# Window attention beside four projections: scores of two chunks issued together, one output bank, one projection bank emptied in mid-slot

## What was changed

The four score banks are 0 to 3, the transposes use 4 and 5, the attention output has bank 6 alone, and all projection tiles use bank 7. Both window score pairs are issued in slot 0 of a step and the context pair in slot 1. The filler pieces per step are 8 (4 around slot 0, none in slot 1, 4 around slot 2), so that a projection tile always ends just before the attention work of slot 0 or slot 2. VectorE and ScalarE do their projection work before the transposed tiles of the slot (`fill_first`); on VectorE this is after `logit` and `gate_out`. The output projection's banks are renumbered.

```diff
+                        slot.scores = [p for p in range(NP) if (scores_at or at)[p] == x]
...
-                return banks[:, O_BANK + k % 2, 256 * kv:256 * kv + 256]
+                return banks[:, O_BANK + k % o_banks, 256 * kv:256 * kv + 256]
...
-                    if x == 0 and gate and k >= 2:
-                        pe.wait_ge(added, k - 1)
+                    if x == 0 and gate and k >= o_banks:
+                        pe.wait_ge(added, k - o_banks + 1)
...
-                    if slot.pair is not None:
-                        scores(slot.k, slot.pair)
+                    for p in slot.scores:
+                        scores(slot.k, p)
...
# VectorE, after logit and gate_out, before the low parts
+                    if fill_first:
+                        fill.upto(half(i))
                     for tile in slot.turns:
                         low(*tile)
...
# ScalarE, after the exponentials, before shift and the high parts
+                    if fill_first:
+                        fill.upto(half(i))
...
# projections on TensorE
-                            if k == 0 and y:
-                                pe.wait_ge(S[BRANCH[y - 1] + "_drained"], 2 * i + ti + 1)
+                            if k == 0 and ti:
+                                pe.wait_ge(S[v + "_drained"], 2 * i + 1)
+                            elif k == 0 and y:
+                                pe.wait_ge(S[BRANCH[y - 1] + "_drained"], 2 * i + 2)
                             elif k == 0 and i:
-                                pe.wait_ge(S["cg_drained"], 2 * i - 1 + ti)
+                                pe.wait_ge(S["cg_drained"], 2 * i)
-                            f, m = mm3(pe, bank(6 + ti), ...)
+                            f, m = mm3(pe, bank(7), ...)
...
# the four readers of the projections: bank(6 + ti) becomes bank(7)
...
-        SLOTS2 = (2 * NB + 2) * 3
+        def pace2(i):
+
+            return min(8 * (i // 3) + (2, 2, 6)[i % 3], ALL_PIECES)
...
-                        lambda i: ALL_PIECES * (i + 1) // (SLOTS2 - 3),
+                        pace2,
...
-                        chain_max=True, waits=[(S["q_lo"], 10)], out_lows=win_o_lo, vz_free=(S["q_lo"], 10))
+                        chain_max=True, waits=[(S["q_lo"], 10)], out_lows=win_o_lo, vz_free=(S["q_lo"], 10),
+                        rings=(4, 4, 6, (4, 5, 6)), o_banks=1, scores_at=(0, 0, 1), fill_first=True)
...
-        HALF_BANKS, HALF_SPREAD = (1, 2), (4, 3)
+        HALF_BANKS, HALF_SPREAD = (1, 2), (4, 6)
...
-            return (0 if ti else 6) + v % 2
+            return (0 if ti else 2) + v % 2
```

More of the change, by code:

```diff
@@ L87, in __init__ @@
         self.k, self.x = k, x
-        self.pair, self.turns, self.exps, self.sums, self.fill = None, [], range(0), False, 0
+        self.pair, self.scores, self.turns, self.exps, self.sums, self.fill = None, [], [], range(0), False, 0
 class Filler:
@@ L881, in mixed_attention @@
                             pT, vsrc, vblocks, bulk, pace, gate=None, chain_max=False, zeroed=None, waits=(), out_lows=None,
-                            q_ready=None, factor=lambda st: 1.0, rings=(2, 2, 4, (2, 3, 4)), vz_free=None):
+                            q_ready=None, factor=lambda st: 1.0, rings=(2, 2, 4, (2, 3, 4)), vz_free=None, o_banks=2, scores_at=None,
+                            fill_first=False):
             T_RING = 2
@@ L918, in mixed_attention @@
                         slot.pair = at.index(x)
+                    if k < N:
+                        slot.scores = [p for p in range(NP) if (scores_at or at)[p] == x]
                     if k >= 2:
@@ L3324, in branch_pe @@
                                 pe.wait_ge(weights_split, u + 1)
-                            if k == 0 and y:
-                                pe.wait_ge(S[BRANCH[y - 1] + "_drained"], 2 * i + ti + 1)
+                            if k == 0 and ti:
+                                pe.wait_ge(S[v + "_drained"], 2 * i + 1)
+                            elif k == 0 and y:
+                                pe.wait_ge(S[BRANCH[y - 1] + "_drained"], 2 * i + 2)
                             elif k == 0 and i:
-                                pe.wait_ge(S["cg_drained"], 2 * i - 1 + ti)
+                                pe.wait_ge(S["cg_drained"], 2 * i)
                             w = slice(k * P, k * P + P)
-                            f, m = mm3(pe, bank(6 + ti), wH[:, u % R, w], wL[:, u % R, w], w2H[ti][:, k, :], w2L[ti][:, k, :], k == 0, k == KC - 1)
+                            f, m = mm3(pe, bank(7), wH[:, u % R, w], wL[:, u % R, w], w2H[ti][:, k, :], w2L[ti][:, k, :], k == 0, k == KC - 1)
                             if ti == 0 and k == 0:
@@ L3342, in branch_act @@
                         act.wait_ge(S["c_v"], i)
-                    act.copy(prod[:, 1 + TN * ti:1 + TN * ti + TN], bank(6 + ti)).then_inc(S["cc_drained"], 1)
+                    act.copy(prod[:, 1 + TN * ti:1 + TN * ti + TN], bank(7)).then_inc(S["cc_drained"], 1)
                     if ti == 0:
@@ L3356, in branch_act @@
                     act.wait_ge(S["c_step"], 3 * i + 3)
-                    act.activation(prod[:, 1 + TN * ti:1 + TN * ti + TN], bank(6 + ti), ACT.Silu).then_inc(S["cg_drained"], 1)
+                    act.activation(prod[:, 1 + TN * ti:1 + TN * ti + TN], bank(7), ACT.Silu).then_inc(S["cg_drained"], 1)
                 if i < LAST:
@@ L3380, in branch_dve @@
                     dve.wait_ge(S["cc_drained"], 2 * i + ti + 1)
-                    dve.tensor_tensor(half, bank(6 + ti), half, ALU.mult).then_inc(S["cx_drained"], 1)
+                    dve.tensor_tensor(half, bank(7), half, ALU.mult).then_inc(S["cx_drained"], 1)
                 split_lo(dve, O0 + 13 + 4 * i)
@@ L3397, in branch_dve @@
                     dve.wait_ge(S["cb_done"], 2 * i + ti + 1)
-                    dve.tensor_tensor(c[:, TN * ti:TN * ti + TN], bank(6 + ti), c[:, TN * ti:TN * ti + TN], ALU.mult)\
+                    dve.tensor_tensor(c[:, TN * ti:TN * ti + TN], bank(7), c[:, TN * ti:TN * ti + TN], ALU.mult)\
                         .then_inc(S["cb_drained"], 1)
```

## What the kernel has to compute

```python
cb, cc, cx, cg, q, k, v, ag = _split(h @ w_in, ...)
# attention: 8 query heads, 2 kv heads, head size 64, blocks of 128 tokens,
# 3 blocks of keys around the query block plus 256 context keys, a sink per head
att = window_attention(rope(q), rope(k), v, k_c, v_c, sink)
y_c = cb * dwconv3(cc * cx) * silu(cg)      # width 512
y_d = att * silu(ag)                        # width 512
x = x + gate * (concat([y_c, y_d]) @ w_out)
```

## The kernel as it stood

| what | value |
|---|---|
| median of three runs | 1994.61 us |
| the profiled execution's own time, its span | 1989.52 us, 1987.7 us |
| TensorE busy over the span | 1940.0 us (98%) |
| VectorE, ScalarE, GpSimd busy | 75%, 46%, 16% |
| stretch 1700 to 1740 us (steady attention): TensorE busy | 40.00 of 40.00 us |
| same stretch: VectorE, ScalarE, GpSimd busy | 30.28, 22.19, 11.90 us |
| stretch 1870 to 1890 us (the last steps): TensorE busy | 8.95 and 7.70 us of 10 |
| one score reduction of 128 x 256 on VectorE (line 1108) | 0.47 us |
| two convolution taps of 128 x 1024 on VectorE (line 3392) | 2.60 us |

### One profiled run, no edit

How to read it: one execution, slowest core, us unless ns; L and a number is a source line. 1 busy time by engine, 2 the same in 40 slices (tenths; PEclk the granted TensorE clock), 3 DMA queues, 4 the chain that set the end, 5 groups by cost and what they waited for, 6 DMA issues and landing times.

```text
span 1987.7 us, 26775 instructions
## 1 busy us (share of the span) xinstructions
PE 1940.0 (98%) x9868; PEld 1606.7 (81%) x9868; DVE 1490.0 (75%) x2598; ACT 906.2 (46%) x1735; POOL 322.9 (16%) x278
## 2 busy tenths in 40 slices
PE   8999999999999999999999999999999999999998
PEld 6777787888888788887788888888878777888786
DVE  7778877688888988878889998684376266777744
ACT  6456644655556543333532243562253245555532
POOL 0043433333432000000200001200020012222200
PEclk9999999999999999999999999999999999999999
DMA  4185951465665555444131156334122310101212
GB/s 166 63 241 169 264 133 43 173 196 177 201 193 175 170 169 155 139 170 147 60 133 43 32 149 157 102 121 149 43 110 75 101 35 27 41 27 44 110 55 95
DMA packets 79825, 241.30 MB, mean 121 GB/s; under 512 B 9296, under 2 KB 24144, under 8 KB 75728
## 3 DMA queue, kind: packets, MB, share of 16 engines
q1 hardware_dynamic: 73120, 192.12, 29.5%
q0 software_dynamic: 4272, 38.75, 8.1%
q10 hardware_dynamic: 2304, 8.73, 1.1%
HBM read 195.57 MB, written 68.16 MB: 133 GB/s over the span
## 4 chain that ended last, share of the span: by engine, by line
PE 86%; DVE 7%; ACT 3%; issue 2%; DMA 1%; POOL 1%; SPq 0%; DVEq 0%; ACTq 0%; POOLq 0%
PE banks L177 26%; PE banks L178 26%; PE banks L179 26%; PE banks L1039 3%; PE banks L1022 3%; PE banks L1055 1%; ACT logits L1232 1%; PE banks L1057 1%; DVE wL L172 1%; DMA raw<-in_wstream 1%; DVE mod_junk L2228 1%; DVE logits L1108 1%; PE banks L356 0%; DVE hm L2248 0%; DVE logits L1144 0%
## 5 line engine op out<-in xcount | busy, mean ns | idle before, releaser
L177 PE MATMUL banks<-u2H,wH 128*128 128x512 f32 (+1 forms) x704 | 259.9, 369 | 6.4 <-POOL u2L L439 3.1
L178 PE MATMUL banks<-u2L,wH 128*128 128x512 f32 (+1 forms) x704 | 255.7, 363 | 0.0
L179 PE MATMUL banks<-u2H,wL 128*128 128x512 f32 (+1 forms) x704 | 255.6, 363 | 0.0
L172 DVE TENSOR_TENSOR wL<-raw,wH 128x1024 fp32r<-128x1024 f32 x101 | 125.6, 1244 | 84.9 <-ACT wH L167 84.7
L1263 POOL TENSOR_SCALAR logits<-logits,stat 128x256 f32<-128x256 f32 (+3 forms) x96 | 120.7, 1297 | 309.3 <-DVE stat L1138 309.2
L2641 DVE SCALAR_TENSOR_TENSOR conv_out<-conv_in,par,conv_out 128x1295 f32<-128x1295 f32 x108 | 162.7, 1568 | 0.6
L177 PEld LDWEIGHTS banks<-u2H,wH 128*128 128x128 f32 x704 | 132.9, 189 | 29.9 <-issue 6.5
L179 PEld LDWEIGHTS banks<-u2H,wL 128*128 128x128 f32 x704 | 132.8, 189 | 21.2
L178 PEld LDWEIGHTS banks<-u2L,wH 128*128 128x128 f32 x704 | 133.0, 189 | 19.7 <-issue 0.2
L167 ACT CAST wH<-raw 128x1024 fp32r<-128x1024 f32 x101 | 105.8, 1047 | 80.7 <-DMA raw<-in_wstream 78.6
L177 PE MATMUL banks<-kpH,formH 128*128 128x512 f32 x336 | 131.9, 393 | 4.4 <-DVE hm L2248 2.4
(11 more groups left out here) (449 smaller groups left out, 5157.4 us busy)
## 6 DMA issues: line engine op xcount, KB each, us to landing
raw<-in_wstream SPq DMA_DIRECT2D x101, 512.0 KB, 3.6
mod_w<-in_mod_w SPq DMA_DIRECT2D x48, 512.0 KB, 4.1
hidden_scratch<-hid SPq DMA_DIRECT2D x64, 256.0 KB, 3.4
sraw<-in_sstream SPq DMA_DIRECT2D x28, 512.0 KB, 5.9
sums_scratch<-in_sblocks POOLq DMA_DIRECT2D x12, 1024.0 KB, 12.0
kpR<-hidden_scratch SPq DMA_DIRECT2D x24, 512.0 KB, 5.6
formR<-sums_scratch SPq DMA_DIRECT2D x28, 256.0 KB, 2.7
side_sum<-side_tap POOLq DMA_DIRECT2D x11, 647.5 KB, 5.3
```

Of the source, the lines that this page charges most:

```text
L172: eng.tensor_tensor(wL[:, u % R, :], raw[:, u % R, :], wH[:, u % R, :].bitcast(F32), ALU.subtract)\
L177: first = pe.matmul(out, aH, bH, start=start, stop=False, skip_group_check=more)
L178: pe.matmul(out, aH, bL, start=False, stop=False, skip_group_check=more)
L179: return first, pe.matmul(out, aL, bH, start=False, stop=stop, skip_group_check=more)
```

## On the chip

The kernel now needs 2.8% more time.

The changed kernel takes 2048.05 us (median of four runs, 2047.88 to 2052.48); the kernel before, run beside it, 1994.73 us. The ratio is 1.0277, with a 95% interval of 1.0259 to 1.0295: 53 us slower, just outside the predicted range on the slow side.

What follows compares the result with a forecast made beforehand. TensorE was taken to bound the stage, busy 40.00 of 40.00 us. Bank waits +37, joined scores -4 and last steps +4 gave +37 us, taken as +32: 2027 us, range 2000 to 2046.

Steps and rivals of the forecast that it cites:

- the size of the waits: TensorE waiting for the single projection bank at slots 2 and 0: 9.2 us per round of four steps, 37 us in all.
- the sum: Whole stage: +37 us of bank waits, -4 for joined scores, +4 for the last steps, +37 us, taken as +32.
- the last steps: End of the stage: filler ends about two slots sooner and uncovers the chain from transposes to low parts, some 4 us.
- The deduction: VectorE may run earlier than placed in the queue, so +32 us was taken instead of +37.
- `cc` and `cg` in time: Projection tiles that ScalarE drains: claimed to be emptied in time, with no wait added to the forecast.
- The joined scores: Joining two score insertions saves dearer first matmuls at switches: 0.25 us for each of 16 steps, 4 us gained.
- The way to the other side: VectorE reaches the drains within TensorE's gaps, only the joined insertions count: 1989 us; chance of faster 0.13.

## Review

### Why the prediction was right and where it fell short

The kernel became 53 us slower, from 1994.7 to 2048.1 us; 2027 us was forecast, with a range of 2000 to 2046. The direction and the mechanism were right, and so was the size of the waits. What failed is the sum that turns waits into time: it let TensorE resume at full speed after every wait, a term put at nothing that was worth about 10 us; it took 4 us for the last steps, which cost 12.8; and it took off 5 us for a VectorE that might run earlier, without a reason.

**The main cause.** With a single projection bank TensorE cannot begin a projection tile before the last is emptied, and VectorE emptied it only behind its score reductions, its gating, in some slots the division and a convolution tap. TensorE waited 35.5 us for sixteen VectorE drains, where it had waited for none. When the same kernel did VectorE's projection work at the head of a slot, and was otherwise unchanged, these waits were 0.8 us and the time 2002.2 us: 46 of the 53 us belong to that order beside a single bank, and not to the number of banks as such. With two projection banks, which also puts the score pairs apart, the waits on the drains were gone too.

**The size of the waits: right.** The prediction laid VectorE's queue beside TensorE's gap of 1.6 us at slot 2 and 3.2 us at slot 0 and came to 2.2, 3.6, 1.7 and 1.7 us in a round of four steps, 37 us in all. In three of the four rounds the waits were 2.15, 3.47 or 4.04, and twice about 1.7 us; the first round had one of 5.12 us and three of 1.25 us and less. All came to 35.5 us. The deduction "as VectorE may run earlier than I place it" had nothing behind it; the waits came out 1.5 us below the sum and not 5. ScalarE was said to empty `cc` and `cg` in time; its waits were 2.6 us.

**The granted clock: a term that was missing.** The sum had TensorE resume at full speed. After the four waits of 3.47 to 5.12 us the granted clock was 0.50, that is 1.2 instead of 2.4 GHz; after the 4.04 us wait that ended at 1721.02 us, for about 5 us, with matmuls 0.43 us apart instead of 0.23, and 2.4 us were lost on top. The four together lost about 10 us, an estimate from these distances and some 21 us of slow matmuls. With VectorE's projection work at the head of the slot no stretch of the steady attention was slow, nor with that work between the division and the score reductions, where the waits on the drains were 5.9 us and the time 2007.6 us: that is 40.5 us less than the changed kernel, of which 29.6 us are waits. The Trainium skill says in "TensorE: Matmul & The Clock Gate", section "HAM oscillation — how this bites in real kernels", that a matmul kernel whose long waits for DMA recur is throttled again after each and pays for every return; here the waits are for a bank, and the trace agrees, with 0.50 after each of the four long ones. The forecast was 21 us short; this term is about 10 of them, the last steps 9 and the deduction 5, which the smaller terms, read from different runs, bring down by a few us.

**The last steps: right in kind, three times too small.** About 4 us were allowed for filler that ends two slots sooner. With the new pace alone the kernel before took 2007.0 us beside 1994.2, 12.8 us more: 7.6 us of waits, on low parts, on GpSimd's half of the division and on a weight split, and most of the rest matmuls at the lower clock (0.76 between 1870 and 1890 us, where it was 1.00).

**The joined scores: right for their own switches, blind to what else they do.** The forecast gained 4 us, 0.25 for each of 16 steps. A step without any wait takes 17.98 us with the joined scores and 18.31 us without, at the same filler: 0.33 us a step, 5.3 us. But with the pairs apart and the rest of the change kept, the time was 2077.2 us, 29 us more: the waits on the drains and low parts grew by 11.3 us, and the clock fell eleven times in the steady attention instead of four. That the scores, ready a slot sooner, let VectorE reach the drain sooner is the likely link.

**The way to the other side.** The prediction named 1989 us if VectorE reached the drains within the gaps. With the drains at the head of the slot it did reach them, and the time was 2002.2 us, still slower than before (ratio 1.0041, interval 1.0021 to 1.0060), and the last steps stay uncovered: from 1870 to 1900 us TensorE waits 12.2 us, where the kernel before waits 3.4.

Two further terms were weighed. Low parts that stand behind the projection work cost 14 us with two projection banks (2022.3 against 2008.0 us with the low parts first); 11.3 us of it are waits on low parts. The forecast did not have this, and in the changed kernel it does not show: its waits on low parts are 4.0 us, all in the last steps. Why is open. That TensorE is already waiting for the bank is not reason enough, since with VectorE's projection work at the head of the slot, still ahead of the low parts, there are next to no bank waits and those on low parts are 4.4 us. The single output bank cost nothing: with it, two projection banks, low parts first and the new pace the kernel took 2008.0 us, against 2007.0 us with the new pace and two output banks. How the changed kernel would do with the old, longer filler was not tried.

### What to carry to other kernels

Before a buffer is made single, lay the queue of the engine that empties it beside the gap the producer has: what counts is not how busy that engine is (73% here, with waits of up to 9.1 us for scores) but what stands ahead of the drain in its fixed order; moving one call was worth 46 us. When a sum comes out as many waits of several microseconds on TensorE, add what the clock takes, read from a place in the trace where it has already happened: the kernel before had one such place, at 1654 to 1658 us after a wait of 2.11 us. And filler that is packed more tightly in the middle is missing at the end: price the last steps of a software pipeline with the filler gone.

### What the runs showed of the hardware that was not expected

The length of a single wait did not decide whether the clock fell, and the first matmul after a wait does not tell it either. TensorE's timeline of the kernel with one projection bank and the score pairs apart:

```profile
1810.40 0.77 PE L177 MATMUL banks<-w2H,wH 128*128 128x512 f32 x1 [2.28 <-DVE prod L3390]
...
1838.75 0.47 PE L177 MATMUL banks<-w2H,wH 128*128 128x512 f32 x1 [2.28 <-DVE cv L3407]
...
1918.68 0.50 PE L177 MATMUL banks<-u2H,wH 128*128 128x512 f32 x1 [4.39 <-DVE cv L3407]
...
1919.70 0.63 PE L177 MATMUL banks<-u2H,wH 128*128 128x512 f32 x1
```

The two waits of 2.28 us are alike and were followed by different clocks: 0.50 from 1810 to 1813 us, 1.00 after the other. After the wait of 4.39 us the first matmul took 0.50 us, as at full clock, and the fall came behind it: from 1919.5 to 1922.5 us the clock was 0.50. In the changed kernel a wait of 3.43 us that ended at 1946.64 us had no fall behind it. With two projection banks and the score pairs apart a wait of 1.74 us that ended at 1700.45 us was followed by a clock of 0.50 from 1702 to 1704 us, and one of 1.74 us that ended at 1801.79 us by 1.00. The kernel before had one such fall too: a clock of 0.61 between 1654 and 1658 us, after a wait of 2.11 us. What else decides it, these runs do not show.
